# Attention masks added in VectorE's pass over the scores, in place of mask products on TensorE

## The diff under test

The masks are stored as 0 and +1e30. The queries are scaled by a negative factor, so that TensorE forms negated scores, and the two forgetting factors change sign. The mask products on TensorE are gone, and with them the copies of the identity and the masks that ScalarE and VectorE wrote for them. `head_max` is now one `tensor_tensor_reduce` for each query tile: it reads the scores from PSUM and the mask from SBUF, writes their sum into `probs`, and takes the minimum along the row. The exponential reads `probs` in place of PSUM, with a scale of -1. TensorE's next scores in a bank wait for `at_max` in place of `at_exp`, since the scores leave PSUM with that pass.

```diff
-    first = np.where(col <= row, 0.0, NEG)
+    first = np.where(col <= row, 0.0, FAR)
...
-        forget[FOXH + h, 2 + h] = 1.0
-        forget[h, 2 + FOXH + h] = -1.0
+        forget[FOXH + h, 2 + h] = -1.0
+        forget[h, 2 + FOXH + h] = 1.0
...
-            ident_scale = float(NOPE + ROPE) ** -0.5
+            latent_scale, half_scale = -float(NOPE + ROPE) ** -0.5, -float(HD) ** -0.5
...
-                bank, r = scores_of(h), h % GH
+                r = h % GH
                 act.wait_ge(at_max, h + 1)
                 for t, (k0, k1) in enumerate(Q_TILES):
-                    ins = nc.scalar.activation(PR[r][:, k0:k1], bank[:, k0:k1], ACT.Exp, bias=SM[:, r, t:t + 1],
+                    ins = nc.scalar.activation(PR[r][:, k0:k1], PR[r][:, k0:k1], ACT.Exp, scale=-1.0, bias=SM[:, r, t:t + 1],
                                                accum_out=SM[:, r, 2 + t:3 + t])
...
-            nc.scalar.copy(IDR, const("ident"))
-            nc.scalar.copy(LATER, const("causal")[:, 0:P]).then_inc(at_mask, 1)
...
-            nc.scalar.copy(EYE, const("ident"))
-            nc.scalar.copy(AFTER, const("causal")[:, 0:P])
-            nc.scalar.copy(KEEP, const("window")).then_inc(at_mask, 1)
...
-            def head_max(h, sink=None):
+            def head_max(h, barred, sink=None):
+
                 r = h % GH
                 dve.wait_ge(at_score, h + 1)
                 for t, (k0, k1) in enumerate(Q_TILES):
-                    ins = nc.vector.tensor_reduce(SM[:, r, t:t + 1], scores_of(h)[:, k0:k1], AX_X, ALU.max, negate=True)
+                    ins = nc.vector.tensor_tensor_reduce(PR[r][:, k0:k1], scores_of(h)[:, k0:k1], barred[:, k0:k1], 1.0, MOST,
+                                                         ALU.add, ALU.min, SM[:, r, t:t + 1])
...
-            chain.link(nc.vector.tensor_scalar(SEL[:, :], W[:, :], TAKEN / 2, NEG, ALU.is_gt, ALU.mult))
-            nc.vector.tensor_tensor(KEEP, SEL[:, :], const("causal"), ALU.add).then_inc(ox_vec, 1)
+            chain.link(nc.vector.tensor_scalar(SEL[:, :], W[:, :], TAKEN / 2, FAR, ALU.is_gt, ALU.mult))
+            chain.link(nc.vector.tensor_tensor(SEL[:, :], SEL[:, :], const("causal"), ALU.add))
...
-                    pe.wait_ge(at_exp, head_of(p, hh) - 1)
+                    pe.wait_ge(at_max, head_of(p, hh) - 1)
...
-                        nc.tensor.matmul(bank[:, k0:k1], roped[:, q], KRZ[:, hh, 0:n], start=False, stop=False,
-                                         skip_group_check=True)
-                        mm = nc.tensor.matmul(bank[:, k1 - P:k1], IDR, LATER, start=False, stop=True, skip_group_check=True)
+                        mm = nc.tensor.matmul(bank[:, k0:k1], roped[:, q], KRZ[:, hh, 0:n], start=False, stop=True,
+                                              skip_group_check=True)
...
-                    nc.tensor.matmul(bank[:, k0:k1], q[:, t * P:(t + 1) * P], key[:, 0:k1 - k0], start=True, stop=False,
-                                     skip_group_check=True)
-                    if p == 0:
-                        pe.wait_ge(ox_vec, 5)
-                    mm = nc.tensor.matmul(bank[:, k0:k1], EYE, KEEP[:, k0:k1], start=False, stop=True, skip_group_check=True)
+                    mm = nc.tensor.matmul(bank[:, k0:k1], q[:, t * P:(t + 1) * P], key[:, 0:k1 - k0], start=True, stop=True,
+                                          skip_group_check=True)
```

More of the change, by code:

```diff
@@ L24 @@
 EPS = 1e-6
-NEG = -1e30
+FAR = 1e30
+MOST = 3e38
 BLOCK = DC * BW
@@ L174, in constants @@
     key = np.arange(S)[None, :]
-    first = np.where(col <= row, 0.0, NEG)
-    put("causal", np.concatenate([first, np.where(key <= row + P, 0.0, NEG)], 1))
-    put("window", np.concatenate([first, np.where((key <= row + P) & (key > row), 0.0, NEG)], 1))
+    first = np.where(col <= row, 0.0, FAR)
+    put("causal", np.concatenate([first, np.where(key <= row + P, 0.0, FAR)], 1))
+    put("window", np.concatenate([first, np.where((key <= row + P) & (key > row), 0.0, FAR)], 1))
     dim = np.arange(0, ROPE, 2, dtype=np.float32) / np.float32(ROPE)
@@ L402, in two_blocks_kernel @@
         ANG = [T[:, k, :] for k in range(2)]
-        IDR, LATER = UH[:, 2, 0:P], UH[:, 2, P:2 * P]
         def nope_of(p):
@@ L417, in head_of @@
             return GH * G_MLA + 2 * p + hh
-        EYE, AFTER = OH[:, 8, 0:P], OH[:, 8, P:2 * P]
-        KEEP = OH[:, 9:11, :].rearrange("p c s -> p (c s)")[:, 0:P + S]
         def turned_query(p):
@@ L479, in two_blocks_kernel @@
         at_q, at_rot, at_qr, at_raw = sem("at_q"), sem("at_rot"), sem("at_qr"), sem("at_raw")
-        at_mask = sem("at_mask")
         at_score, at_max, at_exp, at_prob = sem("at_score"), sem("at_max"), sem("at_exp"), sem("at_prob")
@@ L1001, in _ @@
             tables_of(ACT.Exp)
-            nc.scalar.copy(IDR, const("ident"))
-            nc.scalar.copy(LATER, const("causal")[:, 0:P]).then_inc(at_mask, 1)
             def latent_queries(p):
                 act.wait_ge(at_raw, p + 1 if p == 0 else p + 2)
-                nc.scalar.activation(RAW_ROPE, ACC[:, 512:768], ACT.Copy, scale=ident_scale).then_inc(at_q, 1)
+                nc.scalar.activation(RAW_ROPE, ACC[:, 512:768], ACT.Copy, scale=latent_scale).then_inc(at_q, 1)
                 act.wait_ge(*((at_raw, 2) if p == 0 else (w_used, STREAM["uq"] + p + 1)))
-                nc.scalar.activation(nope_of(p), two(ACC[:, 0:512]), ACT.Copy, scale=ident_scale).then_inc(at_q, 1)
+                nc.scalar.activation(nope_of(p), two(ACC[:, 0:512]), ACT.Copy, scale=latent_scale).then_inc(at_q, 1)
             b = STREAM["wo"]
@@ L1082, in even_queries @@
                 to = roped_of(p) if p < 4 else RAW_ROPE
-                nc.scalar.activation(to, ACC[:, 0:S], ACT.Copy, scale=float(HD) ** -0.5).then_inc(at_q, 1)
+                nc.scalar.activation(to, ACC[:, 0:S], ACT.Copy, scale=half_scale).then_inc(at_q, 1)
             b = STREAM["ewo"]
@@ L1154, in odd_queries @@
                 hold(act, at_qr, odd_rotated(p - 2) if p >= 2 else 0)
-                nc.scalar.activation(T[:, p % 2, :], query_bank(p)[:, 0:S], ACT.Copy, scale=float(HD) ** -0.5).then_inc(at_q, 1)
+                nc.scalar.activation(T[:, p % 2, :], query_bank(p)[:, 0:S], ACT.Copy, scale=half_scale).then_inc(at_q, 1)
             for h in range(IH):
@@ L1639, in _ @@
                 for hh in range(2):
-                    head_max(head_of(p, hh))
+                    head_max(head_of(p, hh), const("causal"))
                 for hh in range(2):
@@ L1724, in _ @@
                 for hh in range(2):
-                    head_max(EVEN + 2 * p + hh, SINK[:, 1, 2 * p - 8 + hh:2 * p - 7 + hh] if p >= 4 else None)
+                    head_max(EVEN + 2 * p + hh, const("causal" if p < 4 else "window"), SINK[:, 1, 2 * p - 8 + hh:2 * p - 7 + hh] if p >= 4 else None)
                 if p == 3:
@@ L1812, in _ @@
             dve.wait_ge(ix_vec, IH)
-            chain.link(nc.vector.tensor_tensor(W[:, :], W[:, :], const("causal"), ALU.add))
+            chain.link(nc.vector.tensor_tensor(W[:, :], W[:, :], const("causal"), ALU.subtract))
             for r in range(TOPK // 8):
@@ L1830, in _ @@
                 for hh in range(2):
-                    head_max(ODD + 2 * p + hh)
+                    head_max(ODD + 2 * p + hh, SEL)
                 for hh in range(2):
@@ L2378, in _ @@
             pe.wait_ge(v_out, 8)
-            pe.wait_ge(at_mask, 1)
             for p in range(PAIRS):
@@ L2397, in _ @@
             for hh in range(2):
-                pe.wait_ge(at_exp, head_of(PAIRS - 1, hh) + 1)
+                pe.wait_ge(at_max, head_of(PAIRS - 1, hh) + 1)
             latent_down(0)
@@ L2452, in even_scores @@
                     h = EVEN + 2 * p + hh
-                    pe.wait_ge(at_exp, h - 1)
+                    pe.wait_ge(at_max, h - 1)
                     if p < 4:
@@ L2458, in even_scores @@
                         at, n = slice(t * P, (t + 1) * P), k1 - k0
-                        nc.tensor.matmul(bank[:, k0:k1], q[:, at], key[:, 0:n], start=True, stop=False, skip_group_check=True)
+                        mm = nc.tensor.matmul(bank[:, k0:k1], q[:, at], key[:, 0:n], start=True, stop=(p >= 4), skip_group_check=True)
                         if p < 4:
-                            nc.tensor.matmul(bank[:, k0:k1], QS[:, 2 * p + hh, at], KS[:, 0:n], start=False, stop=False,
-                                             skip_group_check=True)
-                            mm = nc.tensor.matmul(bank[:, k1 - P:k1], EYE, AFTER, start=False, stop=True, skip_group_check=True)
-                        else:
-                            mm = nc.tensor.matmul(bank[:, k0:k1], EYE, KEEP[:, k0:k1], start=False, stop=True,
+                            mm = nc.tensor.matmul(bank[:, k0:k1], QS[:, 2 * p + hh, at], KS[:, 0:n], start=False, stop=True,
                                                   skip_group_check=True)
@@ L2474, in _ @@
             pe.wait_ge(fg_act, 3)
-            pe.wait_ge(at_mask, 2)
```

(2 more changed lines are left out.)

## The computation

```python
s = jnp.einsum('bnqhgd,bnshd->bnhgqs', qb, kk, preferred_element_type=jnp.float32) * D ** -0.5
...
s = jnp.where(valid[None, :, None, None], s, -jnp.inf)
sink = sinks.astype(jnp.float32).reshape(KVH, G)[None, None, :, :, None, None]
m = jnp.maximum(jnp.max(s, axis=-1, keepdims=True), sink)
e = jnp.exp(s - m)
p = e / (jnp.sum(e, axis=-1, keepdims=True) + jnp.exp(sink - m))
out = jnp.einsum('bnhgqs,bnshd->bnqhgd', p.astype(v.dtype), vv)
```

## Where the time went without the edit

| what | value |
|---|---|
| time, median of 3 runs | 2086.92 us (2086.47 to 2088.6) |
| the profiled execution | 2076.37 us, its span 2074.6 us |
| TensorE matmul busy | 1933.7 us (93%) |
| VectorE busy | 1373.7 us (66%) |
| ScalarE busy | 1010.6 us (49%) |
| TensorE busy in 655 to 765 us (latent attention) | 102.43 of 110 us |
| TensorE busy in 1005 to 1090 us (even layer) | 78.97 of 85 us |
| TensorE busy in 1395 to 1475 us (odd layer) | 62.16 of 80 us |

### One profiled run, no edit

How to read it: one execution, slowest core, us unless ns; L and a number is a source line. 1 busy time by engine, 2 the same in 40 slices (tenths; PEclk the granted TensorE clock), 3 DMA queues, 4 the chain that set the end, 5 groups by cost and what they waited for, 6 DMA issues and landing times.

```text
span 2074.6 us, 25128 instructions
## 1 busy us (share of the span) xinstructions
PE 1933.7 (93%) x9751; PEld 1619.0 (78%) x9751; DVE 1373.7 (66%) x1892; ACT 1010.6 (49%) x1400; POOL 79.3 (4%) x96
## 2 busy tenths in 40 slices
PE   6999899989998999998998999896979999999996
PEld 5888788878887878887786878786768888877775
DVE  4766776677666657666455754558564546588887
ACT  4444544453345644445445433534543445577775
POOL 1000000000000000000000100000010000000001
PEclk9999999999999999999998999998999999999999
DMA  8877477757762357775222885422085757799995
GB/s 283 263 243 236 155 260 244 237 189 251 243 233 71 110 163 255 240 246 152 82 82 82 267 304 182 133 77 82 11 306 168 246 163 234 232 359 364 364 358 176
DMA packets 302637, 432.88 MB, mean 209 GB/s; under 512 B 12019, under 2 KB 254006, under 8 KB 302262
## 3 DMA queue, kind: packets, MB, share of 16 engines
q1 hardware_dynamic: 282496, 356.65, 52.8%
q0 software_dynamic: 17968, 67.55, 9.6%
q10 hardware_dynamic: 2054, 7.06, 0.9%
HBM read 422.83 MB, written 14.68 MB: 211 GB/s over the span
## 4 chain that ended last, share of the span: by engine, by line
PE 81%; DVE 9%; ACT 6%; DMA 2%; issue 2%; ACTq 0%; DVEq 0%; SPq 0%
PE acc L2069 11%; PE acc L2071 10%; PE acc L2070 10%; PE gate_bank L2069 7%; PE gate_bank L2071 6%; PE gate_bank L2070 6%; PE up_bank L2069 6%; PE up_bank L2070 6%; PE up_bank L2071 6%; DVE w_low L1330 3%; ACT w_high L787 3%; PE turn_bank L2200 1%; DMA raw<-in_e_ffn_up 1%; ACT probs L902 1%; PE misc_bank L2138 1%
## 5 line engine op out<-in xcount | busy, mean ns | idle before, releaser
L1330 DVE TENSOR_TENSOR w_low<-raw,w_high 128x2048 fp32r<-128x2048 f32 (+2 forms) x372 | 778.3, 2100 | 311.6 <-ACT w_high L787 309.3
L787 ACT CAST w_high<-raw 128x2048 fp32r<-128x2048 f32 (+2 forms) x372 | 651.2, 1756 | 356.8 <-PE up_bank L2071 186.4
L2069 PE MATMUL gate_bank<-w_high,u_parts 128*128 128x512 f32 (+1 forms) x516 | 205.8, 399 | 18.9 <-DVE w_low L1330 11.1
L2069 PE MATMUL acc<-w_high,hidden_high 128*128 128x512 f32 x482 | 192.0, 398 | 13.6 <-DVE hidden_low L1937 13.0
L2070 PE MATMUL gate_bank<-w_low,u_parts 128*128 128x512 f32 (+1 forms) x516 | 199.7, 387 | 0.0
L2071 PE MATMUL gate_bank<-w_high,u_parts 128*128 128x512 f32 (+1 forms) x516 | 199.6, 387 | 0.0
L2069 PE MATMUL up_bank<-w_high,u_parts 128*128 128x512 f32 (+1 forms) x500 | 193.7, 387 | 0.0
L2070 PE MATMUL up_bank<-w_low,u_parts 128*128 128x512 f32 (+1 forms) x500 | 193.1, 386 | 0.0
L2071 PE MATMUL up_bank<-w_high,u_parts 128*128 128x512 f32 (+1 forms) x500 | 192.9, 386 | 0.0
L2071 PE MATMUL acc<-w_high,hidden_low 128*128 128x512 f32 x482 | 189.2, 393 | 0.0
L2070 PE MATMUL acc<-w_low,hidden_high 128*128 128x512 f32 x482 | 188.6, 391 | 0.0
(11 more groups left out here) (513 smaller groups left out, 3427.2 us busy)
## 6 DMA issues: line engine op xcount, KB each, us to landing
raw<-in_o_exp_gate SPq DMA_DIRECT2D x80, 512.0 KB, 5.2
raw<-in_o_exp_up SPq DMA_DIRECT2D x80, 512.0 KB, 6.6
raw<-in_o_exp_down SPq DMA_DIRECT2D x40, 1024.0 KB, 7.9
raw_ada<-in_e_ada_w POOLq DMA_DIRECT2D x24, 1024.0 KB, 5.9
raw_ada<-in_o_ada_w POOLq DMA_DIRECT2D x24, 1024.0 KB, 5.9
raw<-in_ffn_pre_wg SPq DMA_DIRECT2D x44, 512.0 KB, 6.0
raw<-in_ffn_pre_wu SPq DMA_DIRECT2D x44, 512.0 KB, 7.1
raw<-in_ffn_pre_wd SPq DMA_DIRECT2D x22, 1024.0 KB, 7.9
```

The source lines that it names most:

```text
L787: ins = nc.scalar.copy(dst(WH[c % RING]), src(RAW[RAW_SLOT[c]]))
L1330: ins = nc.vector.tensor_tensor(dst(WL[c % RING]), src(RAW[RAW_SLOT[c]]), dst(WH[c % RING]).bitcast(F32), ALU.subtract)
L2069: nc.tensor.matmul(to, sh, mh, start=first, stop=False, **kw)
```

## A guess before measuring

Bound: the VectorE-ScalarE loop in the odd layer, ScalarE's loop beside nearly full TensorE in the latent stage. Pair costs of 3 to 7 us and 1 us of rest, about +5 us less the gain, gave 2092 us (2085 to 2100).

## On the chip

About level: a run takes 0.36% less time than it did.

The kernel with the change takes 2075.68 us (median of 20 runs, 2071.91 to 2086.49) beside 2084.72 us for the kernel before (20 runs, 2077.13 to 2091.76). The ratio is 0.9964, with a 95% interval of 0.9951 to 0.9977: faster by 0.36%.

The account below looks back on a forecast made before the run.

Parts of the forecast that it names:

- the relief of TensorE: Mask products leaving TensorE, at most 0.24 us each: 1 to 2 us gained over latent and forgetting heads, nothing elsewhere.
- The loops that do not gain: Odd layer (4.36 us a pair) and latent stage: the loop through ScalarE holds TensorE, so little or nothing is gained.
- The forecast cost of 0.15 to 0.35 us a pair: Longer loop from the first head's pass and four exponentials, on some 20 of 24 pairs: 3 to 7 us.
- The split of that cost: Per pair: fused pass 0.05 to 0.2 us more a head, first head only; four exponentials from SBUF 0.03 us each.
- The other side: New pass costs no more than the old; TensorE's relief and shorter score-bank waits remain: about 2083 us; faster 0.07.
- TensorE's longer rest ahead of the odd layer: Ahead of the odd layer TensorE rests longer, which may cost 1 us.

## Review

### Why the prediction was wrong

**The main cause.** The kernel is 0.36% faster because TensorE is granted its full clock for longer, in the stage of the four pairs of forgetting heads of the even layer above all. The mean granted clock of a run has a median of 0.971 in the kernel before and 0.976 in the kernel after; 0.005 of 2080 us is an estimate of 10 us of clock. At a like clock the two are close: at 0.975 or 0.976 eight of the 70 runs of the kernel before with a recorded clock took 2076.85 us in the median, and eight of the 20 runs of the kernel after 2075.3. So most of the 9 us between the medians is clock, as far as single runs can tell.

The 9 us come in two steps. With only the negated scores, the new pass and the exponential from SBUF, and everything else as before, the kernel took 2079.4 us, 5 us less, and its mean clock was already 0.976. With the 16 mask products of the forgetting heads taken away from that kernel as well, it took 2075.47 us, the full gain (2075.68 us for the whole change). The other 80 mask products and the earlier release of the score banks bring nothing that shows.

In the traces the second step makes the stage of the forgetting heads 2.8 us shorter (48.83 to 46.05 us), out of 3.9 us between the medians. A stretch of almost 7 us at 1.2 GHz, which began inside the score products of the second pair, gave way to a shorter one ahead of it, and the granted clock between 1005 and 1065 us rose from 0.94 to 0.97. That is an estimate of 1.8 us of clock; the other 1.0 us is left for the length of the products themselves. All five traces with these products on TensorE have from one to four such stretches of almost 7 us in this stage, and the three traces without them have one of half that length each. That the rest of the 3.9 us is clock is not shown: the single runs' mean clock is the same with and without these 16 products.

**The step that failed: what the relief of TensorE is worth.** The prediction put it at 1 to 2 us over the latent and the forgetting heads, and at nothing elsewhere, from the length of the products at full clock. It took the clock as given, and so put at nothing what a change of the clock brings. The products themselves were sized well enough: about 1 us in the forgetting heads by the estimate above, and nothing in the latent and odd heads (with their masks put back beside the even layer's, the time stayed at 2079.7 against 2079.4 us). Missed was that the even layer's low clock (0.90 from 1005 to 1090 us before) could move. In two traces of the kernel before the four pairs of forgetting heads took 51.74 and 57.38 us, and 45.78 after: 6.0 and 11.6 us, around the 9.0 us between the medians, though these traces differ by several us elsewhere too.

**The loops that do not gain: right, their cost at its lower end.** The prediction said that in the odd layer and the latent stage the loop through VectorE and ScalarE holds TensorE. In the odd layer the loop went from 4.36 to 4.50 us a pair; in the latent stage from 7.67 to 7.82 us, and TensorE now waits 0.36 us for ScalarE's copy ahead of the rotation. The forecast cost of 0.15 to 0.35 us a pair was right at its lower end (first to second pair of window heads: 8.58 to 8.86 us). Added up over the three stages that is an estimate of 2 to 3 us, where 3 to 7 were forecast, and the clock had to outweigh it. With the new pass and all mask products on TensorE, runs at a like clock took 2079.0 us beside 2076.85 for the kernel before.

**The split of that cost: wrong in one half.** The fused pass was put at 0.05 to 0.2 us more for each head. From head to head it takes less: 0.56 us where the plain maximum took 0.66, with 0.29 and 0.42 us for the two tiles and 0.08 us for reading the accumulator, overlapped. What counts on the loop is the time from its start to the first exponential, 0.68 us where it was 0.66. The cost is the exponential's: its median went from 424 ns with PSUM as its source to 448 ns with SBUF. The loop grew by 0.15 us, 0.02 of it the pass, which leaves 0.03 us for each of the four exponentials of a pair, as was allowed. The Trainium skill (Perfetto Trace Analysis, "Optimizing Scalar/DVE Operations") gives ScalarE an access overhead of about 93 ns on SBUF and 51 ns on PSUM; the trace agrees in direction, with 24 ns between the medians.

**The other side: reached in another way.** The strongest way to a faster kernel was put at about 2083 us, through a pass that costs no more and through shorter waits for score banks. The pass does cost hardly more, but the banks bring nothing: with TensorE waiting for the exponential again the kernel took 2075.43 us. TensorE's longer rest ahead of the odd layer, put at 1 us, did not show: there the time from the first pair's first pass to the third pair's took 8.93 us before and 8.32 after.

**What stays open.** The new pass alone, with all masks on TensorE and the old waits, brought 5 of the 9 us, with a ratio of 0.9984 (0.9967 to 1.0001). Its runs have the higher mean clock, and in its trace only one pair of forgetting heads falls to half clock, where the two traces of before have two and four; the stage is 2.9 and 8.6 us shorter than in these. So this part is clock as well, as far as runs and traces show. Why the pass, which takes no product off TensorE, moves these drops is not settled; that it shifts the moments of the score groups by tenths of a microsecond (14.82 to 15.11 us from the third pair to the fourth) is only a guess.

### What to carry to other kernels

Before costing work that leaves TensorE, look for windows with a granted clock near one half in the stage: products there can cost more through the clock than by their length (by the estimate above, 1.8 us beside 1.0 here). Where single runs of one kernel differ by more than the effect (2075 to 2093 us), one trace can show its lucky form, so take the clock of all runs, or a second trace, before reading the price of a stage from it. And a saving on an engine that shares its pace with another loop becomes a wait (0.36 us ahead of the rotation).

### What the runs showed of the hardware

- TensorE's clock fell to 1.2 GHz inside a group of score products of 128 and 256 columns. TensorE had been busy for 3.09 of the 3.10 us before (1014.8 to 1017.9 us), with 0.47 us of idle time ahead of the group, and stayed busy at half clock: 7.00 of 7 us at a granted 0.52. The Trainium skill (TensorE: Matmul & The Clock Gate, "HAM oscillation — how this bites in real kernels") tells of a clock that falls in waits for DMA between groups of products; here it fell without such a wait.
- In the stretch at half clock the same pair of 256-column products took 1.16 us in place of 0.65.
- VectorE's fused add and minimum, with one operand in PSUM, one in SBUF and an output in SBUF, took 0.29 us at 128 and 0.42 us at 256 columns, as long as the plain maximum from PSUM (0.290 and 0.413 us on average in the odd layer), and let the next head follow 0.1 us sooner; the first exponential started 0.02 us later.
